# A transformer block over 512 tokens on eight cores: the products of 64 tokens from split operands to whole fp32 operands in two column halves, with 41 load buffers

## The chip, the cores and the metric

One Trainium2 chip, all 8 cores, one launch. Each core runs the same program on its own 64 of the 512 tokens (and repeats the key and value projections for all 512, so no core sends anything to another). The metric is the device time in microseconds of the slowest core. Within a core, TensorE (PE) multiplies, VectorE (DVE) and ScalarE (ACT) do elementwise work, GpSimd (POOL) does a little, and SyncE (SP) issues the DMA transfers that bring weights from HBM.

## The reference

With `D = 2048`, 512 tokens, 8 heads of 128, four pooling groups of 256, MLP width 8192:

```python
xn = rms_norm(h, g_mix_pre)
q, k, v, o, gi, gf, u = split(xn @ w_in)            # 4 x 1024, 2 x 8, 1024
q, k = silu(causal_depthwise_conv(q, k))
cell = rms_norm(mlstm_chunkwise(q, k, v, gi, log_sigmoid(gf)), g_mlstm)
mix = concat(sigmoid(o) * cell, multiscale_pool(u, w_pool, pool_scale)) @ w_out
h = h + rms_norm(mix, g_mix_post)
ff = square(relu(rms_norm(h, g_ff_pre) @ w_ff1)) @ w_ff2
h = h + rms_norm(ff, g_ff_post)
gate = sigmoid(rms_norm(h, g_ple_gate) @ w_ple_gate)
h = h + rms_norm((p @ w_ple_proj) * gate, g_ple_post)
```

Everything is float32.

## The kernel before

All weights come as one stream of 407 **units** of 512 KB, each a tile of 128 partitions x 1024 floats (two halves of 512 columns, which belong to two slices of 128 of the contraction). `UNIT_ORDER` is the order in which PE uses them: k0 and gates; a **window stage** of 24 steps with k1, v0, v1 (512 tokens) and, between them, the units of the core's own tokens (q0, q1, u0, u1, o0, o1, pool and the first ten of the output projection, `outp`); then `outp` 10 to 15, the attention output, `outh` (16 units, the other half of the output projection), `ple` (4, the embedding), `ff1` and `ff2` (128 each, in 16 chunks of 8 and 8), and `gate` (32). U_MIX, where v1 has ended, is unit 93; outh begins at 99, ple at 115, ff1 at 119, gate at 375.

SP issues the loads in unit order into raw buffers: 6 at first, 4 more when the scores are done, then two with each step of v1 up to 12, and 3 near the end of outh: 25 in all. A load into a used buffer waits until the unit there before has been split.

**Split.** PE multiplies in the fp32r format. To keep fp32 accuracy, each unit is split: ACT copies it to `wh` (fp32r, L742), DVE subtracts to get the rest, `wl` (L983). There are six pairs of wh and wl, so a unit is split at most six ahead of its use; `upto`, `after` and `lead` put these instructions among the other work of ACT and DVE, four or five units ahead of PE.

The activations of the 64 tokens are split the same way and lie side by side as 128 columns (`zst`, `mixc`, `mixp`, `xo`, `hid`, `pst`). `token_unit` (L502, L503) takes them as the stationary operand, and streams 512 columns of wh and of wl for each of the two slices: four matmuls per unit. The result has 128 rows, of which row t and row 64+t add up to token t; `turn` (L517) transposes and adds them by a multiplication with `comb`.

After the MLP and after outh, `post_norm` normalises, adds to the residual `hT` and makes `zf` in two halves; ACT and DVE then split each half into `zst`.

Of the kernel before, what the change touches and what calls it, by code (L numbers as in the profile page):

```python
# [22 lines left out]
F32 = mybir.dt.float32  # L23
# [11 lines left out]
H = 8  # L35
# [65 lines left out]
RAW, RAW_K, RAW_X, RAW_M = 6, 4, 12, 3  # L101
WS = 6
RAW_SLOTS = [(0, RAW), (UNIT["v1", 0] + RAW + WS, RAW_K)]
RAW_SLOTS += [(UNIT["v1", _j] + RAW + WS + RAW_K + 2 * _j, 2) for _j in range(RAW_X // 2)]
RAW_SLOTS += [(U_OUTH + 28, RAW_M)]
# [3 lines left out]
LEAD = 4  # L109
# [3 lines left out]
def ring(slots):  # L113

    uses, last, out = [], [], []
    for u in range(UNITS):
        for start, count in slots:
            if u == start:
                uses, last = uses + [0] * count, last + [None] * count
        slot = min(range(len(last)), key=lambda s: -1 if last[s] is None else last[s])  # L120
        out.append((slot, uses[slot], last[slot]))
        uses[slot] += 1
        last[slot] = u
    return out


RAW_RING = ring(RAW_SLOTS)
W_RING = ring([(0, WS)])


def lead(u):
    for end, start in ((U_PLE, LEAD_START), (U_GATE, LEAD), (UNITS, LEAD)):
        if u < end:
            return LEAD_LAST if end < UNITS and u >= end - 4 else start


def low_on_pool(u):

    return False


LOW_COUNT = []
_made = [0, 0]
for _u in range(UNITS):
    _made[low_on_pool(_u)] += 1
    LOW_COUNT.append(_made[low_on_pool(_u)])


def build(nc, stream, x_t, x_own, params, edge, p_t, out_t):
    ctx = ExitStack()  # L150
    with ctx:
# [7 lines left out]
        wh = sb("wh", [P, WS, 1024], F32R)  # L159
        wl = sb("wl", [P, WS, 1024], F32R)  # L160
# [7 lines left out]
        eps = sb("eps", [P, 1])  # L168
        win = sb("win", [P, NT, T])
# [9 lines left out]
        mixp = sb("mixp", [P, H, 2, T], F32R)  # L179
# [8 lines left out]
        mixc = sb("mixc", [P, H, 2, T], F32R)  # L188
        emb = sb("emb", [P, KT, T])
        cf = sb("cf", [P, H, T])  # L190
        sb("pad", [P, (64 - 4 * RAW_X - 4 - 4 - 4 - 2) * 256])
# [6 lines left out]
        xo = sb("xo", [P, KT, 2, T], F32R, heads)  # L198

        gates = ExitStack()  # L200
        with gates:
# [37 lines left out]
        raw_in = [sem(f"raw_in{s}") for s in range(RAW + RAW_K + RAW_X + RAW_M)]  # L239
        x_in = [sem(f"x_in{j}") for j in range(KT // 2)]  # L240
        names = """par_in edge_in win_in p_in own_in consts hi_ready low_dve low_pool unit_done
            xh_ready xl_ready sq_ready ssq_ready xo_ready stat_mm row_ready k_read y_ready k_done gate_sb
            gate_f gate_x gate_ln gate_rows gate_cols gate_done em_ready ts_ready own_mm own_read q_f q_done
            pool_f pool_hi pool_low mixp_f mixp_hi mixp_low o_sig sg_ready v_read_a v_read_v
            dw_arg dw_ready s_mm p_f n_mm c_sq c_var c_rs c_ready
            cell_mm cf_ready cell_hi cell_low
            y_copy_a y_copy_v y_mm y_sq yg_ready ysum_mm rowp_ready h_half z_ready z_hi z_low h_sq h_red hsum_mm
            rown_ready hs_ready hid_mm hid_f hid_hi hid_low pst_hi pst_low emb_mm emb_ready
# [3 lines left out]
        (par_in, edge_in, win_in, p_in, own_in, consts, hi_ready, low_dve, low_pool, unit_done,  # L252
# [3 lines left out]
         pool_f, pool_hi, pool_low, mixp_f, mixp_hi, mixp_low, o_sig, sg_ready, v_read_a, v_read_v,  # L256
         dw_arg, dw_ready, s_mm, p_f, n_mm, c_sq, c_var, c_rs, c_ready,
         cell_mm, cf_ready, cell_hi, cell_low,
         y_copy_a, y_copy_v, y_mm, y_sq, yg_ready, ysum_mm, rowp_ready, h_half, z_ready, z_hi, z_low, h_sq, h_red,
         hsum_mm, rown_ready, hs_ready, hid_mm, hid_f, hid_hi, hid_low, pst_hi, pst_low, emb_mm, emb_ready,  # L260
# [27 lines left out]
        def raw_of(u):  # L288
            s = RAW_RING[u][0]
            for tile, count in ((raw, RAW), (raw_k, RAW_K), (raw_x, RAW_X)):  # L290
                if s < count:
                    return tile[:, s, :]
                s -= count
            return (scratch[:, 0:1024], scratch[:, 1024:2048], ky[:, :, :].rearrange("p b s -> p (b s)"))[s]
# [7 lines left out]
        def wait_low(eng, u):  # L302

            eng.wait_ge(low_pool if low_on_pool(u) else low_dve, LOW_COUNT[u])
# [24 lines left out]
        def _(sp):  # L329
            def load(u):  # L330
                slot, use, before = RAW_RING[u]
                if before is not None:
                    wait_low(sp, before)
                elif RAW <= slot < RAW + RAW_K:
                    sp.wait_ge(s_mm, TT)
                elif slot >= RAW + RAW_K + RAW_X:
                    sp.wait_ge(unit_done, U_OUTH)
                    sp.wait_ge(cell_mm, 1)
                elif slot >= RAW + RAW_K:
                    sp.wait_ge(unit_done, UNIT["v1", (slot - RAW - RAW_K) // 2] + 1)  # L340
# [28 lines left out]
        def _(pool):  # L369
# [10 lines left out]
            for u in range(UNITS):  # L380
# [1059 lines left out]
```

## Time and profile before

| | |
|---|---|
| median of 3 runs | 790.03 us (789.69 to 791.24) |
| the profiled execution | 788.1 us |
| its slowest core, first to last instruction | 786.4 us (core 6; the others 778.9 to 784.4) |
| PE, PE weight loads, DVE, ACT busy | 700.6, 531.5, 615.2, 491.6 us |
| DMA | 219.51 MB, mean 279 GB/s |
| L983 (wl) and L742 (wh), on the chain that ended last | 19% and 2% |

The page is of the slowest core. A busy PE is one with a matmul in flight, also when it runs at the lower of its two clocks. The DMA share is that of the core's 16 DMA engines. Three stages matter: the window stage (to about 292 us), the mix, norm and embedding (to about 345 us), and MLP and gate.

### The profile page before, as it was taken

Reading aid. Unit: us, or ns where it says so; the run is one execution under the profiler, and the core shown is the slowest. Engines: PE = TensorE matmul, PEld = TensorE weight load, DVE = VectorE, ACT = ScalarE, POOL = GpSimd, SP = SyncE. Lnnn points to the kernel's source line nnn. Section 1 sums busy time; section 2 is a strip of 40 time slices with the busy share of each in tenths; the row PEclk is TensorE's granted clock in tenths of the full one; section 3 lists DMA queues with packets and bytes.
Section 4 is the critical chain, followed back from the end, with each engine's and each line's share of the span. In section 5 each row is a group of like instructions: output and inputs, shape, how many; then the busy total and the mean of one; then the engine's idle time right before and its main releaser. Section 6 shows DMA issues by size and latency. Waiting matters only on the chain.

```text
span 786.4 us, 8524 instructions; the slowest of 8 cores (778.9 to 786.4 us)
## 1 busy us (share of the span) xinstructions
PE 700.6 (89%) x3083; PEld 531.5 (68%) x3083; DVE 615.2 (78%) x701; ACT 491.6 (63%) x552; POOL 6.4 (1%) x13
## 2 busy tenths in 40 slices
PE   7999999999999999889999998688877887788896
PEld 6876788888888888766666656465554555457675
DVE  7926966965666567879999998778887878777896
ACT  6823446453444466568888877676676767675873
POOL 0100000000000000000000000000000000000000
PEclk9999999999999999899999999899899989899998
DMA  8941285497399997989999999999999999999971
GB/s 254 333 149 55 78 264 167 141 286 215 128 290 336 334 328 253 322 286 318 343 319 344 324 336 337 322 345 314 342 323 344 329 330 346 326 340 324 341 274 27
DMA packets 63657, 219.51 MB, mean 279 GB/s; under 512 B 9080, under 2 KB 9336, under 8 KB 63616
## 3 DMA queue, kind: packets, MB, share of 16 engines
q1 hardware_dynamic: 63616, 218.98, 84.8%
q8 instruction: 24, 0.39, 0.2%
q14 instruction: 17, 0.14, 0.1%
HBM read 218.42 MB, written 0.52 MB: 278 GB/s over the span
## 4 chain that ended last, share of the span: by engine, by line
PE 41%; DMA 27%; DVE 25%; ACT 3%; issue 3%; SPq 0%; ACTq 0%; DVEq 0%
DVE wl L983 19%; DMA raw_x<-stream 14%; DMA raw<-stream 8%; PE psA L400 7%; PE psA L401 7%; PE psA L402 7%; PE psB L502 3%; PE psB L503 3%; DMA scratch<-stream 2%; DMA raw_k<-stream 2%; PE psB L400 2%; ACT wh L742 2%; PE psB L401 2%; PE psB L402 2%; PE psA L627 1%
## 5 line engine op out<-in xcount | busy, mean ns | idle before, releaser
L742 ACT ACTIVATE wh<-raw 128x1024 fp32r<-128x1024 f32 x156 | 162.5, 1054 | 91.9 <-PE psA L402 42.2
L983 DVE TENSOR_TENSOR wl<-raw,wh 128x1024 fp32r<-128x1024 f32 x156 | 186.6, 1219 | 36.0 <-ACT wh L742 34.8
L983 DVE TENSOR_TENSOR wl<-raw_x,wh 128x1024 fp32r<-128x1024 f32 x158 | 188.2, 1219 | 25.5 <-ACT wh L742 25.3
L742 ACT ACTIVATE wh<-raw_x 128x1024 fp32r<-128x1024 f32 x158 | 163.6, 1053 | 47.8 <-DMA raw_x<-stream 35.7
L502 PE MATMUL psA<-wh,zst 128*128 128x512 f32 x256 | 119.8, 468 | 38.3 <-DVE wl L983 38.2
L502 PE MATMUL psB<-wh,hid 128*128 128x512 f32 x256 | 111.8, 437 | 26.4 <-DVE wl L983 25.3
L503 PE MATMUL psA<-wl,zst 128*128 128x512 f32 x256 | 111.9, 437 | 0.0
L502 PEld LDWEIGHTS psA<-wh,zst 128*128 128x128 f32 x256 | 55.2, 215 | 74.8 <-issue 44.0
L503 PE MATMUL psB<-wl,hid 128*128 128x512 f32 x256 | 101.3, 396 | 0.0
L502 PEld LDWEIGHTS psB<-wh,hid 128*128 128x128 f32 x256 | 48.4, 189 | 66.6 <-DVE wl L983 45.1
L983 DVE TENSOR_TENSOR wl<-raw_k,wh 128x1024 fp32r<-128x1024 f32 x56 | 67.2, 1220 | 9.8 <-ACT wh L742 9.4
L742 ACT ACTIVATE wh<-raw_k 128x1024 fp32r<-128x1024 f32 x56 | 58.1, 1053 | 13.9 <-DMA raw_k<-stream 10.0
L503 PEld LDWEIGHTS psA<-wl,zst 128*128 128x128 f32 x256 | 55.5, 217 | 10.6
L503 PEld LDWEIGHTS psB<-wl,hid 128*128 128x128 f32 x256 | 48.6, 190 | 6.2
L400 PE MATMUL psA<-xx,wh 128*128 128x512 f32 x128 | 50.5, 395 | 2.4 <-DVE wl L983 2.4
L402 PE MATMUL psA<-wh,xx 128*128 128x512 f32 x128 | 50.6, 396 | 0.0
L400 PE MATMUL psA<-wh,xx 128*128 128x512 f32 x128 | 50.6, 396 | 0.0
L401 PE MATMUL psA<-wl,xx 128*128 128x512 f32 x128 | 50.6, 396 | 0.0
L401 PE MATMUL psA<-xx,wh 128*128 128x512 f32 x128 | 50.5, 394 | 0.0
L402 PE MATMUL psA<-xx,wl 128*128 128x512 f32 x128 | 50.1, 391 | 0.0
L400 PEld LDWEIGHTS psA<-xx,wh 128*128 128x128 f32 x128 | 24.0, 188 | 9.4 <-DVE wl L983 3.0
L983 DVE TENSOR_TENSOR wl<-scratch,wh 128x1024 fp32r<-128x1024 f32 x24 | 28.7, 1218 | 2.2 <-ACT wh L742 2.1
(213 smaller groups left out, 953.9 us busy)
## 6 DMA issues: line engine op xcount, KB each, us to landing
raw_x<-stream SPq DMA_DIRECT2D x158, 512.0 KB, 18.4
raw<-stream SPq DMA_DIRECT2D x157, 512.0 KB, 11.7
raw_k<-stream SPq DMA_DIRECT2D x56, 512.0 KB, 18.3
scratch<-stream SPq DMA_DIRECT2D x24, 512.0 KB, 18.9
ky<-stream SPq DMA_DIRECT2D x12, 512.0 KB, 18.4
xin<-x_t SPq DMA_DIRECT2D x8, 512.0 KB, 13.4
hT<-x_own SPq DMA_DIRECT2D x1, 512.0 KB, 6.8
out_t<-hT SPq DMA_DIRECT2D x4, 128.0 KB, 2.0
```

Of the source, the lines that this page charges most:

```text
L400: pe.matmul(out, a[0], b[0], start=first, stop=False)
L401: pe.matmul(out, a[0], b[1], start=False, stop=False)
L402: return pe.matmul(out, a[1], b[0], start=False, stop=last)
L502: pe.matmul(out, st, hi_of(u)[:, S * k:S * (k + 1)], start=first and k == 0, stop=False)
L503: mm = pe.matmul(out, st, lo_of(u)[:, S * k:S * (k + 1)], start=False, stop=last and k == 1)
L627: mm = pe.matmul(psA[:, 2 * S:2 * S + T], ones[:, :], sq[:, kt, :], start=kt == 0, stop=kt == KT - 1)
L742: act.activation(hi_of(u), raw_of(u), ACT.Copy).then_inc(hi_ready, 1)
L983: dve.tensor_tensor(lo_of(u), raw_of(u), hi_of(u).bitcast(F32), ALU.subtract).then_inc(low_dve, 1)
```

## The change

- **Whole operands.** `token_unit` becomes `wide_unit`: no split. The stationary operand is the float32 activation of one slice, 128 x 64, the streamed one the raw buffer itself. The first slice's result goes to partitions 0 to 63 of the PSUM bank, the second's to 64 to 127, so the two matmuls of a unit use two halves of the array's columns. `turn` adds the halves as before. This holds for o0, o1, outp, outh, ple, ff1, ff2 and gate: 340 of 407 units. k, gates, v, q, u and pool stay split.
- The splits of activations go too: `zst`, `mixc`, `hid`, `pst` and the low half of `mixp` are no longer made. POOL makes `xo` from the input and its gains, instead of copying it.
- **Buffers.** A raw buffer of a whole unit is free when PE has used it (`unit_done`), that of a split unit when it is split. There are 41: 6, then 4 when the scores are done, 3 after the attention output (`raw_n`), 13 during v1, 3 at the end of the transposes after it, and 12 (`raw_w`) where wh and wl were, from the end of the last split unit (93) on. `ring` gives each load the buffer that is free first, by the planned places.

```diff
-def ring(slots):
+def ring(units, free_at):
+    free, uses, last, out = list(free_at), [0] * len(free_at), [None] * len(free_at), {}
+    for u in units:
+        slot = min(range(len(free)), key=lambda s: (free[s], -1 if last[s] is None else last[s]))
+        out[u] = (slot, uses[slot], last[slot])
+        uses[slot] += 1
+        last[slot] = u
+        free[slot] = u - LEAD_START + 1 if split(u) else u + 1
+    return out
...
             def load(u):
-                if before is not None:
+                if before is not None and split(before):
                     wait_low(sp, before)
+                elif before is not None:
+                    sp.wait_ge(unit_done, before + 1)
...
-            def token_unit(u, out, x, kts, first, last):
-                wait_low(pe, u)
+            def wide_unit(u, out, x, kts, first, last):
+                slot, use, _ = RAW_RING[u]
+                pe.wait_ge(raw_in[slot], 16 * (use + 1))
                 for k, kt in enumerate(kts):
-                    st = both(x, kt)
-                    pe.matmul(out, st, hi_of(u)[:, S * k:S * (k + 1)], start=first and k == 0, stop=False)
-                    mm = pe.matmul(out, st, lo_of(u)[:, S * k:S * (k + 1)], start=False, stop=last and k == 1)
+                    mm = pe.matmul(out[T * k:T * (k + 1), :], x[:, kt, :], raw_of(u)[:, S * k:S * (k + 1)],
+                                   start=first, stop=last)
                 mm.then_inc(unit_done, 1)
...
                 for b in range(2):
                     k0, k1 = 8 * b, 8 * b + 8
-                    act.wait_ge(z_ready, 2 * stage + b + 1)
-                    act.activation(zst[:, k0:k1, 0, :], zf[:, k0:k1, :], ACT.Copy).then_inc(z_hi, 1)
...
-            for u in range(UNITS):
-                if u == GATES + 1:
-                    pool.wait_ge(xh_ready, KT)
-                    pool.wait_ge(xl_ready, KT)
-                    pool.wait_ge(sq_ready, KT // 2)
-                    pool.tensor_copy(xo[:, :, :, :], xx[:, :, :, 0:T]).then_inc(xo_ready, 1)
+            pool.tensor_tensor(xo[:, :, :], xin[:, :, 0:T], gains(C_MIX_PRE, 0, KT), ALU.mult).then_inc(xo_ready, 1)
```

PE in the MLP, in a chunk's second product, before (L502 and L503 are token_unit, L517 is the turn of the next chunk's hidden tile):

```order
L502 MATMUL psB<-wh,hid 128x512 [waits low_dve]
L503 MATMUL psB<-wl,hid 128x512
L502 MATMUL psB<-wh,hid 128x512
L503 MATMUL psB<-wl,hid 128x512
L517 MATMUL psA<-comb,hs 128x64 [waits hid_f,hs_ready]
L517 MATMUL psA<-comb,hs 128x64 x3
```

The same place in the changed kernel (L506 is wide_unit, raw_w, raw_x and raw_n are raw buffers):

```order
L506 MATMUL psB<-raw_w,hr 64x512 [waits raw_in40]
L506 MATMUL psB<-raw_w,hr 64x512
L506 MATMUL psB<-raw_x,hr 64x512 [waits raw_in19]
L506 MATMUL psB<-raw_x,hr 64x512
L521 MATMUL psA<-comb,hs 128x64 [waits hid_f,hs_ready]
L521 MATMUL psA<-comb,hs 128x64 x3
```

A unit has two instructions instead of four, and waits for its load (`raw_in`) instead of for DVE.

SP about the end of the window stage, before (the row of hT stands ahead of the load of unit 121):

```order
L341 DMA raw_x<-stream 128x1024 [waits unit_done] x2
L341 DMA raw_x<-stream 128x1024 [waits low_dve]
L341 DMA raw_k<-stream 128x1024 [waits low_dve] x3
L341 DMA raw_x<-stream 128x1024 [waits low_dve] x2
L341 DMA raw<-stream 128x1024 [waits low_dve]
L341 DMA raw_x<-stream 128x1024 [waits low_dve]
L354 DMA hT<-x_own 128x1024 [waits n_mm]
```

And in the changed kernel:

```order
L349 DMA raw_x<-stream 128x1024 [waits unit_done] x2
L349 DMA raw<-stream 128x1024 [waits unit_done]
L349 DMA raw_k<-stream 128x1024 [waits unit_done]
L349 DMA raw_w<-stream 128x1024 [waits unit_done] x5
L362 DMA hT<-x_own 128x1024 [waits n_mm]
L363 DMA pin<-p_t 128x2x64
L349 DMA raw_w<-stream 128x1024 [waits unit_done] x7
L349 DMA raw_x<-stream 128x1024 [waits unit_done]
L349 DMA raw_n<-stream 128x1024 [waits n_mm] x3
```

Twelve loads in a row now go to buffers that are free once unit 92 is used; before, each of these loads waited for the split of a unit 22 to 25 places ahead of it.

DVE in the normalisation after outh, before (zf is the normalised activation, hsq its sum of squares for the next norm):

```order
L1289 TENSOR_TENSOR zf<-hT,par 128x512 [waits h_half]
L1284 TENSOR_TENSOR yg<-yg,rowp 128x512
L1277 TENSOR_TENSOR zst<-zf,zst 128x8x64 [waits z_hi,dve_chain]
L1287 TENSOR_TENSOR hT<-hT,yg 128x512
L1289 TENSOR_TENSOR zf<-hT,par 128x512 [waits h_half]
L1277 TENSOR_TENSOR zst<-zf,zst 128x8x64 [waits z_hi]
L983 TENSOR_TENSOR wl<-raw,wh 128x1024 [waits hi_ready]
L983 TENSOR_TENSOR wl<-raw_x,wh 128x1024 [waits hi_ready] x2
L983 TENSOR_TENSOR wl<-raw,wh 128x1024 [waits hi_ready]
L1296 TENSOR_REDUCE hsq<-sq 128x64 [waits h_sq]
```

And in the changed kernel:

```order
L1239 TENSOR_TENSOR zf<-hT,par 128x512 [waits h_half]
L1236 TENSOR_TENSOR yg<-yg,rowp 128x512
L1237 TENSOR_TENSOR hT<-hT,yg 128x512 [waits dve_chain]
L1239 TENSOR_TENSOR zf<-hT,par 128x512 [waits h_half]
L1244 TENSOR_REDUCE hsq<-sq 128x64 [waits h_sq]
L1221 COPY ysb<-psB 128x512 [waits y_mm,unit_done]
```

The splits of the activation and of the weights are gone from between the steps.

## Rows read from the trace of the kernel before

**Rows 1.** The view by stretches: busy time of each engine, clock, DMA share, GB/s.

```profile
core 6: us, PE busy (x) PEld busy (x) DVE busy (x) ACT busy (x) POOL busy (x), PEclk, DMA share, GB/s
40.00:224.00 184.00, 183.12 (x825) 144.84 (x823) 124.51 (x183) 79.86 (x89) 0.00 (x0) 0.99 0.56 169
224.00:300.00 76.00, 76.00 (x387) 63.59 (x386) 44.73 (x47) 37.92 (x43) 0.00 (x0) 0.98 0.99 328
300.00:312.00 12.00, 11.11 (x59) 8.81 (x58) 8.72 (x18) 8.19 (x12) 0.00 (x0) 1.00 0.62 200
312.00:340.00 28.00, 25.92 (x136) 22.31 (x136) 21.28 (x26) 15.81 (x23) 0.00 (x0) 0.88 0.99 324
340.00:356.00 16.00, 12.16 (x52) 8.96 (x51) 15.10 (x15) 10.77 (x13) 0.00 (x0) 0.89 0.76 269
356.00:480.00 124.00, 111.87 (x460) 76.51 (x458) 118.76 (x121) 101.53 (x114) 0.00 (x0) 0.99 1.00 332
480.00:708.00 228.00, 179.46 (x664) 123.58 (x664) 183.59 (x176) 159.26 (x163) 0.00 (x0) 0.91 1.00 333
708.00:762.00 54.00, 48.11 (x246) 38.47 (x247) 46.59 (x51) 39.65 (x50) 0.00 (x0) 0.94 0.99 337
762.00:764.00 2.00, 2.00 (x14) 1.79 (x13) 2.00 (x3) 1.53 (x2) 0.00 (x0) 1.00 0.21 80
```

**Rows 2.** Waits from 480 to 708 us: waiter, releaser, total us, times, longest.

```profile
ACT wh L742 <- DMA raw_x<-stream: 32.1, 61, 1.1
PE psA L502 <- DVE wl L983: 26.2, 13, 3.1
```

**Rows 3.** The page's costliest groups: the largest group of splits on DVE.

```profile
L983 DVE TENSOR_TENSOR wl<-raw_x,wh 128x1024 fp32r<-128x1024 f32 x158 | 188.2, 1219 | 25.5 <-ACT wh L742 25.3
```

**Rows 4.** Timeline (start, us, instruction): split matmuls at the full clock, then the half.

```profile
599.44 0.40 PE L503 MATMUL psB<-wl,hid 128*128 128x512 f32 x1
599.68 0.39 PE L502 MATMUL psB<-wh,hid 128*128 128x512 f32 x1
...
609.38 0.63 PE L502 MATMUL psA<-wh,zst 128*128 128x512 f32 x1
609.81 0.63 PE L503 MATMUL psA<-wl,zst 128*128 128x512 f32 x1
```

**Rows 5.** Timeline: two whole fp32 matmuls of 512 columns (x2: two records each).

```profile
70.03 1.02 PE L558 MATMUL psB<-gsb,gsel 32*8 32x512 f32 x2
70.89 0.59 PE L559 MATMUL psB<-gsb,gsel 32*8 32x512 f32 x1
```

**Rows 6.** Timeline: whole fp32 matmuls with 64 stationary columns, and their weight loads.

```profile
292.42 7.25 PE L596 MATMUL psA<-v,dw 128*64 128x129 f32 x64
...
L596 PEld LDWEIGHTS psA<-v,dw x64: 133/137/137, 292.4 to 299.3; 128*64 128x64 f32 x64
```

**Rows 7.** The chain that ended last: one turn.

```profile
767.90 0.84 PE psA L517 x8
```

**Rows 8.** DMA before the window stage's last third: a stretch, and SP's timeline.

```profile
206.00:213.00 7.00, 7.00 (x31) 5.64 (x31) 6.62 (x13) 2.96 (x3) 0.00 (x0) 1.00 0.00 1
...
215.30 7.58 SPq L341 DMA_DIRECT2D raw<-stream  x5
```

**Rows 9.** Timeline: the last matmul of the last gate unit.

```profile
774.42 0.40 PE L503 MATMUL psB<-wl,zst 128*128 128x512 f32 x1
```

**Rows 10.** Timeline: from the MLP's last unit to the first gate unit.

```profile
724.03 1.00 PE L627 MATMUL psA<-sq,ones 128*128 128x64 f32 x8
...
731.32 0.63 ACT L892 ACTIVATE zst<-zf 128x512 fp32r<-128x512 f32 x1 [1.33 <-DVE zf L1289]
...
732.79 0.50 PE L502 MATMUL psB<-wh,zst 128*128 128x512 f32 x1 [0.77 <-DVE zst L1277]
```

**Rows 11.** Timeline: outh begins; the first half of zf after it is ready.

```profile
307.53 0.50 PE L502 MATMUL psB<-wh,mixc 128*128 128x512 f32 x1 [0.26 <-DVE mixc L1254]
...
339.83 0.63 ACT L892 ACTIVATE zst<-zf 128x512 fp32r<-128x512 f32 x1 [1.31 <-DVE zf L1289]
```

More of the change, by code:

```diff
@@ L108, with split @@
 LEAD_START = WS - 1
-LEAD = 4
 LEAD_LAST = 2
-def ring(slots):
-    uses, last, out = [], [], []
-    for u in range(UNITS):
[L117 to L121, printed above, removed]
+def split(u):
+    return UNIT_ORDER[u][0] in ("k0", "k1", "v0", "v1", "q0", "q1", "u0", "u1", "pool", "gates")
+SPLIT_END = 1 + max(u for u in range(UNITS) if split(u))
+FREE_AT = [0] * RAW + [UNIT["v1", 1]] * RAW_K + [U_MIX + 2] * RAW_N
+FREE_AT += [UNIT["v1", _j // 2] + 1 for _j in range(RAW_X)] + [U_OUTH] * RAW_M + [SPLIT_END] * RAW_W
+def ring(units, free_at):
[3 more added lines that the diff above has]
+        out[u] = (slot, uses[slot], last[slot])
         uses[slot] += 1
         last[slot] = u
+        free[slot] = u - LEAD_START + 1 if split(u) else u + 1
     return out
-RAW_RING = ring(RAW_SLOTS)
-W_RING = ring([(0, WS)])
+RAW_RING = ring(range(UNITS), FREE_AT)
+W_RING = ring([_u for _u in range(UNITS) if split(_u)], [0] * WS)
 def lead(u):
[L132 to L146, printed above, removed]
+    return LEAD_LAST if u >= U_PLE - 4 else LEAD_START
+LOW_COUNT = {_u: _i + 1 for _i, _u in enumerate(W_RING)}
+HI_COUNT = LOW_COUNT
 def build(nc, stream, x_t, x_own, params, edge, p_t, out_t):
@@ L168, in build @@
         eps = sb("eps", [P, 1])
+        own = ExitStack()
+        with own:
+            xo = sb("xo", [P, KT, T], F32, own)
+        hs = sb("hs", [P, 2, S])
         win = sb("win", [P, NT, T])
@@ L289, in raw_of @@
             s = RAW_RING[u][0]
-            for tile, count in ((raw, RAW), (raw_k, RAW_K), (raw_x, RAW_X)):
+            for tile, count in ((raw, RAW), (raw_k, RAW_K), (raw_n, RAW_N), (raw_x, RAW_X)):
                 if s < count:
@@ L441, in own_unit @@
                         pe.wait_ge(xo_ready, 1)
+                if name[0] == "o":
+                    wide_unit(u, out, xo, (2 * j, 2 * j + 1), j == 0, j == 7)
+                    return
                 wait_low(pe, u)
@@ L446, in own_unit @@
                     first, last = kt == 0, kt == KT - 1
-                    if name[0] == "o":
-                        pe.matmul(out, both(xo, kt), w[0], start=first, stop=False)
-                        mm = pe.matmul(out, both(xo, kt), w[1], start=False, stop=last)
-                    else:
-                        mm = three(out, x_of(kt, 0, P), w, first, last)
+                    mm = three(out, x_of(kt, 0, P), w, first, last)
                 mm.then_inc(unit_done, 1)
@@ L732, in upto @@
             def upto(end):
-                for u in range(cursor[0], min(end, UNITS)):
+                for u in range(cursor[0], min(end, SPLIT_END)):
+                    if not split(u):
+                        continue
                     slot, use, _ = RAW_RING[u]
@@ L847, in _ @@
             o_sigmoid(0)
-            after("o1", 5)
-            act.wait_ge(mixp_f, 2)
-            act.activation(mixp[:, :, 0, :], scratch[:, 0:H * T].rearrange("p (n t) -> p n t", t=T),
-                           ACT.Copy).then_inc(mixp_hi, 1)
             own_copy("o1")
@@ L1273, in post_norm @@
                 dve.wait_ge(rowp_ready, stage + 1)
-                def low(b):
-                    k0, k1 = 8 * b, 8 * b + 8
-                    dve.wait_ge(z_hi, 2 * stage + b + 1)
-                    dve.tensor_tensor(zst[:, k0:k1, 1, :], zf[:, k0:k1, :], zst[:, k0:k1, 0, :].bitcast(F32),
-                                      ALU.subtract).then_inc(z_low, 1)
                 if stage == 0:
@@ L1290, in post_norm @@
                        .then_inc(z_ready, 1)
-                low(1)
-                upto((U_PLE, U_GATE)[stage] + 8)
                 dve.wait_ge(h_sq, 2 * stage + 2)
```

203 lines of the change are left out of this document (77 added, 126 removed).

## The prediction, made before the changed kernel ran

> **What bounds the kernel now.** Read the view by stretches first, for the DMA share beside the engines. Up to 224 us PE is always busy while DMA is at 0.56: there the multiplications of 512 tokens are the limit. From 224 us on DMA works at 0.99 to 1.00 and 328 to 337 GB/s until about 762.4 us, except in two places: 0.62 from 300 to 312 us and 0.76 from 340 to 356 us [rows 1]. So from 224 us on the end is set by the stream, however the chain of waits is coloured by wl. The waits say the same: from 480 to 708 us PE waits for DVE's wl (26.2 us ahead of ff1's units), but behind that ACT waits for loads, 32.1 us for raw_x alone [rows 2]; DVE passes on DMA's lateness. At 333 GB/s one unit of 524,288 bytes takes 1.575 us. After the last load there are 24 us more (762.4 to 786.4 us), in which DVE still splits the gate's units: these are set by DVE, 1.22 us a unit [rows 3], not by the stream.
>
> **What a unit costs on PE.** Before: four matmuls that start 0.233 us apart at the full clock (599.44, 599.68: 0.24), 0.43 at the half [rows 4], so 0.93 or 1.72 us. After: two whole fp32 matmuls of 512 columns. The trace has such: L558 has two records and the next matmul starts 0.86 us later [rows 5], 0.43 a record. Two after each other would take 1.72 us; together in two halves of the array 0.86. No row of before shows two matmuls in two column halves, so both are bounds: 0.86 and 1.72. I take 0.86, as the halves write to different partitions and hold different weights; each half's record overlaps the other half's next one. Where PE must wait for each unit's load, the last record of a unit runs alone: three record times, 1.29 us, still under 1.575.
>
> On this choice there is advice from the Trainium skill. "TensorE: Matmul & The Clock Gate", Part 3, says that tiles in different column groups run concurrently, and gives 2.38 times for three of 32 columns; at that efficiency (0.79) two halves would take 1.08 us a unit, an estimate from that page, and the sum below stays as it is. No run here shows it yet.
>
> A second rule of it speaks against the change. On weight loads: the row on the attention output shows 64 whole fp32 matmuls with 64 stationary columns in 7.25 us, 0.113 each, though their loads take 0.137 each [rows 6]; they overlap. The same page, "What overlaps and what doesn't", lets a load overlap only where the row group differs, and column halves share their rows. By the rule a unit would pay 4 x 0.137 more, 1.41 us; by the row nothing. The trace disagrees with it here, and I go by the row.
>
> **The change part by part.**
> - Window stage: 26 whole units (16 of o, 10 of outp) at 0.86 for 0.93: 2 us less at best, and 1.72 would be 26 x 0.79 = 21 us more. I take nothing. PE was the limit, so the 26 splits that leave ACT and DVE gain nothing; their cover was PE.
> - Buffers there: a split unit frees its raw buffer five units before use, a whole one only after it. With 6 buffers this shortens the reach of the loads in the last third. By the ring, when PE ends v1 unit 0 (224 us), the changed kernel has issued the loads up to 72; the old one issued five more between 215.3 and 222.9 us, the last being 74 [rows 8]. From 226 us on both are limited by the stream, so about 3 loads are behind: 3 x 1.575 = **+4.7 us** on the last load. Bounds: 0, if DVE's lateness was what stopped the old one (DMA stood still from 206 to 213 us with DVE busy 6.6 of 7 [rows 8]) and costs the new one less; 5 loads, 8 us, if the split of v1 units is late too. PE does not starve: by that ring each unit lands 8 us or more ahead of its use.
> - The two dips: (1 - 0.62) x 12 = 4.6, 0.01 x 28 = 0.3, 0.24 x 16 = 3.8: 8.7 us [rows 1]. PE stands at units 95 to 99 in the first and at 119 in the second, and 25 buffers are full. With 41, at 305 us about 122 units have landed, 23 ahead of PE, and at 332 us 137, 18 ahead: never full. So **-8.7 us**. The wait for n_mm ahead of hT on SP (unit 121) lies within loads already issued. Bounds: -8.7, and 0 if something else holds SP.
> - Last load: 762.4 - 8.7 + 4.7 = **758.4 us**.
> - The MLP then must not be slower than its stream. outh starts about 1.4 us earlier (no split of cf, which is of the size of a half of zst, 732.79 - 731.32 = 1.5 us [rows 10]), runs without waits for wl 16 x 0.86 + 6 turns and sums x 0.84 = 19 us instead of 25, and zf's first half is ready near 332 us instead of 339.8 [rows 7, 11]; PE starts ff1 there instead of at 345. A chunk of 16 units takes 13.8 + 0.84 us, 0.92 a unit: 18 units of lead are gone in 18 / (1/0.92 - 1/1.575) = 40 us, and from about 372 us PE follows the stream. So what is late next is the load. The last ff2 unit lands 32 x 1.575 = 50.4 us before the end, at 708.0.
> - Between MLP and gate: from the last ff2 matmul to zf took 7.3 us (724.03 to 731.32), then 1.5 us for zst [rows 10], now gone. The gate's first unit can run near 709.3 + 7.3 = 717 us with 5 units landed; at 0.86 PE catches up within 12 us. So all 32 gate units hide behind the stream, where DVE's 1.22 us a unit set the end before.
> - The end: last load 758.4, its unit 1.3, then the chain after the last unit, which the change leaves: from 774.8 us to 786.4, 11.6 us [rows 9]. Sum 771.3 us, that is **15.1 us less** than the span of 786.4.
> - xo on POOL needs only the input, is one POOL instruction of the first stage as before, and o0 reads it some 160 us later: nothing.
>
> The profiled execution took 788.1 us for a span of 786.4, so it would be 773.0; it lay 1.9 us under the median of the runs, 790.03. Against that median: 790.0 - 15.1 = **775 us**.
>
> **Rivals.**
> 1. *The halves do not run together* (slower). One mechanism: PE takes the second matmul only when the first is done, 1.72 us a unit, over the stream's 1.575. For it: no row shows two halves at once, and records of one stationary shape follow each other strictly. Against it: they need different array columns and PSUM partitions. Price: window 21 us; outp 4 x 0.79 = 3 and outh 7; minus 1.4: zf at 370 us instead of 339.8; MLP 256 x 1.72 + 20 x 0.84 = 457, to 827; norm 7.3; gate 32 x 1.72 + 4 = 59, to 893; end 11.6: 905, so 909 us. It decides from where a unit takes more than (708 - 332 - 17) / 256 = 1.40 us.
> 2. *They overlap partly*, about 1.5 us a unit: MLP from 341 to 742, gate to 802, end 814, with the window's 15 us 829 at worst; near 1.4 it is 780 to 790.
> 3. *The clock stays low* with matmuls that come one by one: at the half clock two halves take 1.72 us a unit. For it: 0.91 mean from 480 to 708 us, where PE waits most [rows 1]. Against it: PE at the half clock is never idle, and the rows of before show it return. If it stayed low from 332 us on, MLP 457 to 789, and 867 at the end, 870 us.
> 4. *The stream is slower*, or stalls anew in another place, so that the gain goes: 15 us over the 534 us from 224 to 758 are 2.8%, 324 GB/s instead of 333. For it: PE now reads the loaded buffers itself and up to 41 loads are queued. Against it: in before 332 to 337 GB/s held whatever the engines did. 783 to 792 us.
>
> **How the numbers follow.** Forecast 0.70 (own range 766 to 785: lag 0 to 5 loads, units of 0.86 to 1.3 us); rival 1: 0.13; rival 2: 0.06; rival 3: 0.03; rival 4: 0.08. 775 is the likeliest. The range of 765 to 800 holds the forecast, rival 4 and the mild end of rival 2; it leaves out rivals 1 and 3 and some of 2. No change means within 0.2% (788.5 to 791.6), about what a measurement of this kernel can tell. Faster: the forecast, and 0.08 of rivals 2 and 4: 0.78. Same: 0.04 of rival 4 and 2. Slower: rivals 1, 3 and the rest: 0.18.
>
> **What would show it.** Right: L506 matmuls of a unit whose pairs start about 0.43 us apart or less on average, 0.86 us a unit where loads have landed (outh, the first 40 us of the MLP); DMA share 0.99 or more from 226 us to 758, without dips at 300 and 345; L506 waiting for raw_in from 372 us on; zf to first gate matmul without zst; the last matmul of the gate within 2 us of the last landing. Wrong: starts of 0.43 us a record with no two at once and units of 1.72 us (rival 1); a granted clock near 0.5 through the MLP (rival 3); a share of 1.00 at under 328 GB/s (rival 4); the last load before 755 or after 763 us shows the lag wrongly sized; a DMA dip between 226 and 300 us shows the ring shorter than I count.

## The result

Five runs of the changed kernel took 794.67 us in the median (793.82 to 812.51; the longest is a disturbed execution and not in the ratio), five of the kernel before beside them 789.69 us (788.76 to 791.24). The ratio is 1.0061, with a 95% interval of 1.0036 to 1.0087: **slower by 0.6%**, about 5 us. Forecast were 775 us and a gain of 15. The profiled execution has a span of 792.8 us (core 5; the others 786.8 to 791.9), 6.4 more than before.

The page of the changed kernel, cut to busy times, slices and chain (a slice is 19.8 us):

```profile
PE 681.4 (86%) x3083; PEld 354.4 (45%) x3083; DVE 212.2 (27%) x338; ACT 141.2 (18%) x189; POOL 5.6 (1%) x13
PE   6789999999999999999977777787777677778985
DMA  4386146648449999999999999999999999999992
PE 50%; DMA 44%; DVE 4%; ACT 1%; issue 1%; SPq 0%; ACTq 0%; DVEq 0%
```

DVE falls from 615 to 212 us and ACT from 492 to 141, as the change says. From the thirteenth slice on the stream is full to the end: nothing is left of DVE on the chain but 4%. The loss must therefore lie before 240 us, and the first digits of DMA and PE are low. The view by stretches (columns as in [rows 1]) gives it with numbers. First the one row of the kernel before that [rows 1] lacks:

```profile
0.00:40.00 40.00, 35.77 (x165) 30.44 (x166) 34.08 (x47) 28.97 (x36) 4.68 (x11) 1.00 0.92 293
```

and the changed kernel:

```profile
0.00:40.00 40.00, 27.74 (x115) 22.85 (x116) 17.56 (x30) 15.53 (x19) 1.15 (x10) 0.94 0.38 121
40.00:224.00 184.00, 180.67 (x793) 141.29 (x794) 121.29 (x175) 79.21 (x90) 2.75 (x1) 0.97 0.56 178
224.00:300.00 76.00, 76.00 (x368) 51.14 (x366) 22.50 (x31) 15.58 (x18) 0.00 (x0) 1.00 0.92 299
300.00:312.00 12.00, 12.00 (x71) 8.68 (x68) 1.61 (x4) 1.75 (x3) 0.00 (x0) 1.00 1.00 340
340.00:356.00 16.00, 15.97 (x97) 9.03 (x98) 8.70 (x12) 2.60 (x6) 0.00 (x0) 1.00 1.01 345
480.00:708.00 228.00, 171.53 (x674) 43.04 (x670) 8.92 (x21) 5.38 (x9) 0.00 (x0) 0.96 1.01 332
776.00:778.00 2.00, 1.80 (x8) 0.33 (x8) 0.42 (x1) 0.00 (x0) 0.00 (x0) 1.00 0.29 119
```

The two dips of [rows 1] are gone (1.00 and 1.01 for 0.62 and 0.76) and the stream runs at 332 GB/s from 480 us on, as forecast. But in the first 40 us DMA has a share of 0.38 where it had 0.92, and PE has 115 matmul records where it had 165. The last load lands near 776.6 us (0.29 of the last row's two) instead of 762.4.

The bytes add up. Against the rows of before the stream is short of (293 - 121) x 40 us = 6.9 MB in the first stretch, gains (178 - 169) x 184 = 1.7 MB in the second and loses (328 - 299) x 76 = 2.2 MB in the third: 7.4 MB, 14 units or 22 us behind at 300 us. The two dips that are gone give back (340 - 200) x 12 + (345 - 269) x 16 = 2.9 MB, 8.7 us. That leaves 13.5 us, and the last load is 14.2 us later.

SP's timeline shows what holds the loads (start and length in us; `raw` is a load of the weight stream, `xin` one of x). The kernel before, two rows of it:

```profile
9.68 2.06 SPq L341 DMA_DIRECT2D raw<-stream  x1
11.78 2.81 SPq L346 DMA_DIRECT2D xin<-x_t  x2
```

The changed kernel:

```profile
1.72 0.46 SPq L349 DMA_DIRECT2D raw<-stream  x1
...
12.49 0.33 SPq L349 DMA_DIRECT2D raw<-stream  x1
...
20.74 0.33 SPq L349 DMA_DIRECT2D raw<-stream  x1
...
40.18 2.17 SPq L354 DMA_DIRECT2D xin<-x_t  x2
```

Before, six weight loads and all of x are issued by 14.6 us. Now the weight loads come 8 to 11 us apart (the next two at 30.56 and 38.82), and since the loads of x stand between them in SP's order, x is complete only after 42 us. The reason is in `ring`. A split unit u is noted as freeing its buffer at `u - LEAD_START + 1`, which is `u - 4`. For unit 0 that is -4: less than the 0 of the five buffers that nobody has used. So unit 1 also gets buffer 0, frees it at -3, and so on up to unit 4:

```
unit                     0  1  2  3  4  5  6  7  8  9
buffer, kernel before    0  1  2  3  4  5  0  1  2  3
buffer, changed kernel   0  0  0  0  0  1  2  3  4  5
```

Five loads share one buffer, and each waits until the unit before is split. The same function plans the pairs of wh and wl, so units 0 to 4 also share one pair, and a split may write a pair only when PE has used the unit there before. That second wait is the one that ends last in the trace, as ACT's rows show:

```profile
10.15 1.06 ACT L748 ACTIVATE wh<-raw 128x1024 fp32r<-128x1024 f32 x1 [1.64 <-DMA raw<-stream]
...
18.39 1.06 ACT L748 ACTIVATE wh<-raw 128x1024 fp32r<-128x1024 f32 x1 [5.02 <-PE psA L407]
```

The split of unit 1 waits 5.02 us for PE to end with unit 0, that of unit 2 6.59 us for unit 1. Loading, splitting and multiplying take turns instead of overlapping. PE's last score matmul, which marks the end of the window stage's work on the scores, came 17 us later than before (the last number of the times is its start):

```profile
L481 PE MATMUL psB<-qf,kf x64: 217/275/275, 209.8 to 242.5; 128*128 128x64 f32 x64
```

In the kernel before it started at 225.5 us. Two theories then. A: the change itself is worth what I forecast, and the slow start costs some 17 us. B: the slow start is hidden or costs little, and the whole fp32 products or the buffers give less than forecast.

### The profile page after: what moved, and what is told of

It reads as the page before. It is cut to its first block, busy times and chain, and to the rows that moved or that the text cites. A ratio compares the mean times of both kernels' runs of the same rounds, so it can differ in the third digit from the quotient of the medians.

```text
span 792.8 us, 7443 instructions; the slowest of 8 cores (786.8 to 792.8 us)
## 1 busy us (share of the span) xinstructions
PE 681.4 (86%) x3083; PEld 354.4 (45%) x3083; DVE 212.2 (27%) x338; ACT 141.2 (18%) x189; POOL 5.6 (1%) x13
## 4 chain that ended last, share of the span: by engine, by line
PE 50%; DMA 44%; DVE 4%; ACT 1%; issue 1%; SPq 0%; ACTq 0%; DVEq 0%
DMA raw_w<-stream 14%; DMA raw_x<-stream 12%; PE psB L506 12%; DMA raw<-stream 8%; PE psA L405 7%; PE psA L407 7%; PE psA L406 7%; DMA raw_k<-stream 5%; PE psA L506 3%; DMA ky<-stream 2%; DMA raw_n<-stream 2%; PE psB L405 2%; PE psA L521 2%; PE psB L407 2%; PE psB L406 2%; PE psA L527 1%
## 5 line engine op out<-in xcount | busy, mean ns | idle before, releaser
L954 DVE TENSOR_TENSOR wl<-raw,wh 128x1024 fp32r<-128x1024 f32 x60 | 70.9, 1220 | 50.1 <-ACT wh L748 49.7
L748 ACT ACTIVATE wh<-raw 128x1024 fp32r<-128x1024 f32 x60 | 62.1, 1054 | 78.8 <-DMA raw<-stream 36.0
L506 PE MATMUL psB<-raw_x,hr 128*64 128x512 f32 x160 | 43.7, 626 | 14.4 <-DMA raw_x<-stream 14.3
L506 PE MATMUL psA<-raw_x,zf 128*64 128x512 f32 x156 | 41.2, 612 | 16.5 <-DMA raw_x<-stream 16.5
L506 PE MATMUL psA<-raw_w,zf 128*64 128x512 f32 x160 | 44.0, 651 | 12.8 <-DMA raw_w<-stream 12.4
L506 PE MATMUL psB<-raw_w,hr 128*64 128x512 f32 x164 | 43.5, 618 | 10.3 <-DMA raw_w<-stream 10.0
L405 PEld LDWEIGHTS psA<-xx,wh 128*128 128x128 f32 x128 | 25.4, 198 | 21.6 <-DVE wl L954 15.2
L506 PEld LDWEIGHTS psA<-raw_x,zf 128*64 128x64 f32 x156 | 8.7, 137 | 48.7 <-DMA raw_x<-stream 40.2
L405 PEld LDWEIGHTS psA<-wh,xx 128*128 128x128 f32 x128 | 24.0, 188 | 12.7 <-issue 7.3
L506 PEld LDWEIGHTS psA<-raw_w,zf 128*64 128x64 f32 x160 | 9.4, 140 | 44.5 <-DMA raw_w<-stream 35.4
L506 PEld LDWEIGHTS psB<-raw_x,hr 128*64 128x64 f32 x160 | 8.6, 135 | 44.3 <-DMA raw_x<-stream 34.6
L406 PEld LDWEIGHTS psA<-xx,wh 128*128 128x128 f32 x128 | 25.4, 199 | 5.7
L407 PEld LDWEIGHTS psA<-xx,wl 128*128 128x128 f32 x128 | 25.1, 196 | 5.8
L506 PE MATMUL psA<-raw,zf 128*64 128x512 f32 x76 | 20.4, 613 | 8.2 <-DMA raw<-stream 8.2
```

The lines of the kernel that those rows point to most:

```text
L405: pe.matmul(out, a[0], b[0], start=first, stop=False)
L406: pe.matmul(out, a[0], b[1], start=False, stop=False)
L407: return pe.matmul(out, a[1], b[0], start=False, stop=last)
L506: mm = pe.matmul(out[T * k:T * (k + 1), :], x[:, kt, :], raw_of(u)[:, S * k:S * (k + 1)], start=first, stop=last)
L748: act.activation(hi_of(u), raw_of(u), ACT.Copy).then_inc(hi_ready, 1)
L954: dve.tensor_tensor(lo_of(u), raw_of(u), hi_of(u).bitcast(F32), ALU.subtract).then_inc(low_ready, 1)
```

## The experiments

Ratios are always to the kernel before, run on the same chip.

### The first loads in buffers of their own

```
-        free[slot] = u - LEAD_START + 1 if split(u) else u + 1
+        free[slot] = max(0, u - LEAD_START + 1) if split(u) else u + 1
```

> The changed kernel, with one difference: in the plan of buffers a split unit's buffer counts as free at place 0 at the earliest. In the changed kernel it is u - 4, which is negative for the first units, so that loads 0 to 4 all go to the same buffer, one after the other, and the input's loads queue behind them on SP. Theory A (this start is the whole miss): PE's place in the window stage moves back by the 17.0 us that lie between the ends of the last scores in the two traces (242.5 and 225.5 us); time 794.7 - 17 = 777.7 us (775 to 780), DMA share 0.9 or more in the first 40 us, last load near 759 us. Rival B (the stream or the longer hold of the window stage's buffers takes the gain): the first stage gets 17 us faster, but DMA then waits for buffers, and the time stays over 785 us.

The `max` is in the function that plans buffers and pairs, so both get places of their own.

Measured: 780.55 us (780.12 to 781.74), ratio 0.9841 [0.9824, 0.9858], 1.6% faster than the kernel before: 777.1 us on the scale of the median of 789.7, where 775 was forecast. By the two ratios one `max` gives back 17.4 us. That is the upper end: the two kernels ran on different chips, and on this one the kernel before took 793.28 us, with a lower granted clock on cores 6 and 7 (about 0.95). The medians as measured are 14.1 us apart, and on a third chip e1's ratio is 0.99 (below), which makes it 12.7. So the slow start costs 13 to 17 us. The slowest core (7), by stretches:

```profile
0.00:40.00 40.00, 34.71 (x148) 29.40 (x149) 33.99 (x46) 28.66 (x35) 3.83 (x11) 0.89 0.89 285
206.00:212.00 6.00, 6.00 (x39) 3.87 (x37) 2.54 (x5) 0.00 (x0) 0.00 (x0) 1.00 0.07 19
224.00:300.00 76.00, 76.00 (x378) 51.99 (x377) 15.93 (x21) 13.31 (x16) 0.00 (x0) 1.00 0.97 318
300.00:312.00 12.00, 11.96 (x81) 8.11 (x81) 4.12 (x14) 1.37 (x4) 0.00 (x0) 1.00 0.99 340
480.00:708.00 228.00, 165.67 (x666) 39.82 (x664) 8.49 (x20) 5.37 (x9) 0.00 (x0) 1.00 1.01 333
760.00:764.00 4.00, 4.00 (x24) 1.81 (x22) 1.28 (x3) 0.42 (x1) 0.00 (x0) 1.00 0.61 250
```

The start is back at 0.89, and the last load lands at 760 + 0.61 x 4 = 762.4 us on this core. On core 0 it is 756.9:

```profile
756.00:760.00 4.00, 3.72 (x22) 1.65 (x20) 0.50 (x2) 0.00 (x0) 0.00 (x0) 1.00 0.22 87
```

Core 7 had the lower clock in the first 40 us (0.89). 758.4 was forecast.

### The same slow start in the kernel before

```
-        slot = min(range(len(last)), key=...)
+        slot = 0 if u < 5 and len(last) == RAW else min(range(len(last)), key=...)
```

> The kernel before, with the changed kernel's plan for its first ten loads only (0 to 4 all in buffer 0). Theory A: the window stage is bound by PE, so the whole delay comes through to the end: 789.7 + 17 = 807 us (803 to 810). Rival (DMA has idle time in the window stage, in which the stream catches up, so the start costs little): 790 to 794 us; then the miss lies elsewhere.

Measured: 806.64 us (804.79 to 810.14), ratio 1.0173 [1.0137, 1.0208], so 13.7 us, less than the 17 that theory A gave and clearly not nothing. The edit, too, covers buffers and pairs, of both of which there are six at that point; the two aren't separated. DMA in the first 40 us, in the place of the old dip and after it:

```profile
0.00:40.00 40.00, 27.86 (x116) 22.64 (x117) 17.24 (x29) 15.42 (x19) 1.16 (x10) 0.91 0.38 121
300.00:312.00 12.00, 12.00 (x53) 9.66 (x52) 7.09 (x7) 4.74 (x6) 0.00 (x0) 1.00 1.01 343
312.00:340.00 28.00, 27.02 (x167) 22.61 (x165) 21.40 (x33) 19.20 (x26) 0.00 (x0) 1.00 0.80 265
```

The first row is the changed kernel's own start. The other two show that the old standstill isn't saved by being late: it has moved. The kernel before lost 4.6 us from 300 to 312 us [rows 1]; here that stretch is full, and 0.20 x 28 = 5.6 us are lost in the next one. Where the 3 us between 17 and 13.7 went, no row shows. The slow start is the cause, shown from both sides: taken out of the new kernel it gives back 13 to 17 us, put into the old one it costs 13.7.

### What removed the dips: 25 buffers instead of 41

The forecast said that the dips go because 25 buffers are full and 41 are not. So e1 again with 16 buffers never used (the three of `raw_n`, one of `raw_x`, the twelve of `raw_w`):

```
+for _s in (10, 11, 12, 25, *range(29, 41)):
+    FREE_AT[_s] = 10 ** 6
```

> As e1_first_loads, but only 25 buffers used: the 12 in place of wh and wl, the three of raw_n and the thirteenth of raw_x are left out of the plan. If the 41 buffers are what removed the dips of DMA at 300 and 345 us, they return, 8.7 us: e1 + 6 to 10 us. If it is the shorter mix and norm stage (no splits of weights and activations, outh not waiting for wl), loads need only be some 23 units ahead of PE, and the time is e1 + 0 to 2 us.

Measured: 783.71 us (782.92 to 784.42), ratio 0.9881 [0.9863, 0.99], 3.2 us more than e1 beside it.

```profile
300.00:312.00 12.00, 11.96 (x70) 5.84 (x66) 2.62 (x6) 1.14 (x3) 0.00 (x0) 1.00 0.93 296
340.00:356.00 16.00, 16.00 (x80) 6.31 (x78) 1.70 (x4) 2.63 (x6) 0.00 (x0) 0.96 0.97 310
```

With 25 buffers the stream moves 296 and 310 GB/s in the two stretches on this core (1), at e1's 333 a loss of 1.3 + 1.1 = 2.4 us, not of 8.7. On cores 4 and 7 more of the first dip is left, a share of 0.65 and 0.68. So neither expectation hit: the 16 added buffers are worth 3.2 us. What took away the rest of the dips isn't divided. The whole operands shorten this stage (no split of `cf`, `zst`, `pst`, and no waits for wl), so that PE frees buffers earlier. And the stream is further behind when it gets there: by 300 us it has moved 66.0 MB in the median of the cores, for 68.3 in the kernel before, 4 units fewer, so the buffers are less full.

### Both slices of a unit into the same half

Is it the two halves that make a unit cost 0.86 us? Here both slices go to one half, the next unit to the other:

```
-                    mm = pe.matmul(out[T * k:T * (k + 1), :], ...
+                    h = k if half is None else half
+                    mm = pe.matmul(out[T * h:T * (h + 1), :], ...
```

> As e1_first_loads, but both slices of a unit go to the same column half, and the next unit's to the other (the embedding's four units stay as they are). If halves overlap only where neighbouring instructions use different halves, then where loads have landed (outh) a unit takes three record times, 3 x 0.43 = 1.29 us, instead of 0.9; if PE reorders freely it stays at 0.9; if it could not overlap at all it would be 1.72. The total by theory A (the stream bounds the MLP, and a unit of 1.29 us is under 1.575): window stage 26 x 0.4 = 10 us longer, of which only the part before the stream saturates counts, 6 x 0.4 = 2.4 us, and up to 2 at the end: e1 + 2 to 5 us. Where PE is the bound instead: e1 + 20 us or more.

Measured: 785.66 us (784.97 to 787.61), ratio 0.9907 [0.9886, 0.9928], 5.1 us more than e1. Two neighbouring units whose loads had landed, in PE's timeline (start, length; two whole fp32 matmuls of one unit are four records):

```profile
306.66 0.59 PE L507 MATMUL psB<-raw_x,mixp 128*64 128x512 f32 x1
306.67 0.64 PE L507 MATMUL psB<-raw_k,mixp 128*64 128x512 f32 x1
307.09 0.59 PE L507 MATMUL psB<-raw_x,mixp 128*64 128x512 f32 x1
307.14 0.59 PE L507 MATMUL psB<-raw_k,mixp 128*64 128x512 f32 x1
307.52 0.59 PE L507 MATMUL psB<-raw_x,mixp 128*64 128x512 f32 x1
```

The unit in `raw_x` and the one in `raw_k` start 0.01 us apart and go on side by side, in steps of 0.43 us, so both together take 1.72 us, 0.86 each. In the program all of the first unit stands before the second: its third and fourth record (307.52 and the next, 0.43 later) start after the second unit's first. Within one half the records do follow each other, 0.43 us apart. And a unit that waits for its load takes the whole 1.72 us, as in the MLP, where PE was busy for 165.67 us with the halves inside the unit:

```profile
480.00:708.00 228.00, 226.07 (x671) 75.20 (x669) 8.50 (x20) 5.37 (x9) 0.00 (x0) 1.00 1.00 333
499.45 1.93 PE L507 MATMUL psB<-raw_x,hr 128*64 128x512 f32 x4
501.00 1.93 PE L507 MATMUL psB<-raw,hr 128*64 128x512 f32 x4
```

The units start 1.55 us apart though one takes 1.72: the next one runs in the other half. That is why 1.72 us a unit doesn't bound the MLP here, and DMA keeps its share of 1.00. In the medians of the eight cores the last load lands 3.0 us later than in e1 (760.6 for 757.6), and from there to the end it takes 3.9 us more (19.9 for 16.0); which units lose them I have not looked at.

### More early buffers, fewer split pairs

From 206 to 232 us the stream still stands or limps (0.07 in e1), and I put that down to the six buffers between it and the splits. The room for more could come from wh and wl: 8, 10 or 12 early buffers with 5, 4 or 3 pairs, so splits 4, 3 or 2 units ahead. The edit, with 8 (the loads that SP issues between those of x stay eight at most, and the `max` of e1 is in):

```
-RAW, RAW_K, RAW_N, RAW_X, RAW_M, RAW_W = 6, 4, 3, 13, 3, 12
-WS = 6
+RAW, RAW_K, RAW_N, RAW_X, RAW_M, RAW_W = 8, 4, 3, 13, 3, 10
+WS = 5
```

> On top of e1_first_loads (0.9841 of before, 777.1 us on the scale of 789.7): eight raw buffers for the first stages instead of six, five wh/wl pairs instead of six, so splits are made four units ahead instead of five; ten buffers instead of twelve in the room that the pairs leave; 41 buffers as in e1. Theory A (the end of the time is the stream; near the end of the window stage only six buffers stand between the stream and the splits, so the stream stands still there: share 0.07 from 206 to 212 us and 0.66 from 224 to 232 in e1): a whole unit frees its buffer only after it, each early buffer more lets one load more be done before 224 us, and the shorter lead of the splits one more per buffer held less long: 1 to 3 loads, 1.6 to 4.7 us less than e1, 772 to 776 us, ratio 0.978 to 0.982; DMA share over 0.30 from 206 to 212 us. Theory B (DVE's blocks of window sums, 5 to 7 us, are what stops the stream there, and with four units of lead they now also stop PE): as e1 or up to 5 us slower, PE share in the window stage under that of e1 and its last score matmul later.

> As the run before, with ten early raw buffers, four wh/wl pairs (lead 3), eight buffers in their room. Theory A: 2 to 6 loads more done before 224 us than in e1, 3 to 9 us less than e1, 768 to 774 us; with the stream at 333 GB/s from 224 us on. The floor: 219.43 MB from 224 us on at that rate. Theory B: lead 3 is 3 units of 1.9 us of PE, shorter than DVE's longest block, PE waits for wl in the window stage and the last scores end 2 to 8 us later, as e1 or slower.

> As the run before, with twelve early raw buffers, three wh/wl pairs (lead 2), six buffers in their room. Theory A: as with ten or 1 to 3 us less. Theory B: the splits come late all through the window stage, 184 us long with PE its limit: 5 to 20 us slower than e1. Between the two I expect the turn of the curve here: no better than with ten.

> The kernel of e1_first_loads once more, as the measure for the three runs beside it on the same chip: 0.984 of before, within 0.3%.

On this chip every run of the kernel before took over 802 us, its cores 6 and 7 at a granted clock of about 0.93, so no ratio is given and the comparison is among the four:

| early buffers, pairs | median | span of core 0 | PE busy, stream from 40 to 224 us, core 0 | stream from 224 to 300 us, core 0 |
|---|---|---|---|---|
| 6, 6 (e8) | 786.53 us | 774.9 | 183.1 us, 166 GB/s | 327 GB/s |
| 8, 5 (e5) | 792.16 us | 775.0 | 179.4 us, 160 GB/s | 325 GB/s |
| 10, 4 (e6) | 813.02 us | 801.8 | 167.0 us, 150 GB/s | 262 GB/s |
| 12, 3 (e7) | 833.70 us | 824.8 | 156.0 us, 133 GB/s | 212 GB/s |

Theory A of these runs falls: no row of them is faster. With 8 the median is 5.6 us longer and core 0 takes as long as with 6; with 10 and 12 all cores are slower. What waits is PE, on DVE's wl. From 40 to 224 us, core 0, first 12 buffers, then 6 (waiter, releaser, total us, times, longest):

```profile
PE psB L405 <- DVE wl L954: 20.8, 8, 5.6
PE psA L405 <- DVE wl L954: 7.0, 2, 6.5
```

```profile
PE psB L405 <- DVE wl L954: 0.6, 1, 0.6
PE psA L405 <- DVE wl L954: 0.3, 1, 0.3
```

That is 27.8 us for 0.9, and a single wait is up to 6.5 us long. Behind DVE stands ACT, which makes wh first; with 10 buffers, from 100 to 224 us:

```profile
DVE wl L954 <- ACT wh L748: 24.0, 10, 7.2
```

A lead of five units covers what the two engines do between two splits, a lead of two doesn't. The waits are a good half of the 50 us that core 0 loses with 12; the granted clock of the stretch also falls, to 0.88 from 1.00, and I have not divided the rest. Theory A was out by 30 us and more for 10 buffers: it counted buffers and left out the engines that empty them. Theory B had the cause and too little of it: 5 to 20 us for 12 buffers, where 47 were measured.

### The o product split as before

The forecast put a price on the later release of whole units in the window stage: 3 loads, 4.7 us. Here the 16 units of o are split again and multiplied in four fp32r matmuls each; the rest is e1. They are multiplied with the wrong activations, so the output isn't the reference's, and only the time is read.

```
-    return UNIT_ORDER[u][0] in ("k0", "k1", "v0", "v1", "q0", "q1", "u0", "u1", "pool", "gates")
+    return UNIT_ORDER[u][0] in ("k0", ..., "gates", "o0", "o1")
```

> On top of e1_first_loads: the 16 units of the o product are split and multiplied in four fp32r matmuls as before the change; outp and everything from the MLP on stays whole. Values of the o product are not kept: its stationary operand is the first parts of 128 tokens' x (of the last tile for o1), so the time alone is read. By its ring, 68 loads stand ahead of the first raw_x load instead of 65. Theory A (the lag of my prediction: a split unit frees its raw buffer five units early, so the whole o units cost 3 loads of 1.575 us at the end of the window stage, and the end is the stream): 2 to 3 loads earlier, 3 to 5 us less than e1, last load 3 to 5 us earlier; share from 206 to 224 us over that of e1. Theory B (the window stage's end is set by PE and DVE together, and the 16 splits take the time of DVE that the window sums need; 1.4 us more of PE): as e1 within 1 us, or up to 3 us slower, scores' last matmul 1 to 3 us later.

> The kernel of e1_first_loads, as the measure for the run beside it on the same chip: 0.984 of before, within 0.3%.

Measured: 778.78 us, ratio 0.9842 [0.9803, 0.9881], and e1's kernel beside it 782.51 us, ratio 0.99 [0.9866, 0.9934], where 0.984 within 0.3% was expected. The medians are 3.7 us apart, the ratios 4.6; the intervals overlap a little, so the size is known to a few us only. The traces agree in the mechanism. The medians of the eight spans are 773.2 and 778.2 us, those of the last landing 756.9 and 761.3. On core 0, first with o split:

```profile
40.00:224.00 184.00, 183.13 (x832) 145.28 (x830) 124.16 (x183) 80.50 (x89) 0.00 (x0) 0.99 0.55 171
224.00:232.00 8.00, 8.00 (x40) 6.56 (x39) 4.28 (x4) 2.51 (x4) 0.00 (x0) 1.00 0.97 334
754.00:758.00 4.00, 3.71 (x20) 1.53 (x20) 0.85 (x2) 0.38 (x1) 0.00 (x0) 1.00 0.39 142
```

then with o whole:

```profile
40.00:224.00 184.00, 183.13 (x827) 141.97 (x825) 113.12 (x173) 69.76 (x79) 0.00 (x0) 0.99 0.57 163
224.00:232.00 8.00, 8.00 (x42) 5.69 (x42) 2.60 (x3) 2.70 (x4) 0.00 (x0) 1.00 0.93 264
758.00:762.00 4.00, 3.67 (x20) 1.56 (x20) 1.08 (x3) 0.42 (x1) 0.00 (x0) 1.00 0.83 301
```

By 232 us the kernel with o split has moved 8 x 184 + 70 x 8 us = 2.0 MB more, 3.9 units, and its last load lands near 755.6 us, the other's near 761.3. The DMA share doesn't show this (0.55 and 0.57), the bytes do. PE is as busy in both.

So splitting o costs DVE and ACT 16 splits and gains time. A version that keeps o's values would need both parts of x for o1 while v1's buffers already take the place of x; that wasn't tried. The fastest kernel with the reference's computation is e1: 0.9841 and 0.99 of the kernel before on two chips, 777 and 782 us on its scale.

## Why the prediction was wrong

**The step that failed** is "Buffers there", in the change part by part. It took the new `ring` and read it at the end of the window stage (the loads up to 72, 3 loads of lag) and again at the dips; it never read the ring's first ten loads, nor what the same function plans for the pairs, and so took the start as unchanged, a term of nothing without a reason. Measured, it is 13 to 17 us: a share of 0.38 for 0.92 in the first 40 us, and a last load 14.2 us later than before where it was forecast 4.0 earlier. The row of the first 40 us stood in no group. The ring's key puts a negative number ahead of an unused buffer's 0, which the arithmetic `u - 4` gives at once for unit 0. The nearest rival of the forecast was rival 4, "stalls anew in another place" (0.08), but it was priced over the stretch from 224 to 758 us, and the stall is ahead of 224. The forecast's own sign for it, "a DMA dip between 226 and 300 us shows the ring shorter than I count", is there in the 0.92 from 224 to 300 us, though what was short is the ring's start.

**Two terms of the sum were mis-sized as well.** With the slow start taken out, medians over the eight cores of one execution each, on three chips (the last landing as above, from the share of the last stretch):

| | moved by 300 us | last load landed | from there to the end | span |
|---|---|---|---|---|
| kernel before | 68.3 MB | 757.8 us | 24.5 us | 784.1 us |
| e1 | 66.6 MB | 757.6 us | 16.0 us | 774.2 us |
| e1 again, third chip (e10) | 66.0 MB | 761.3 us | 16.6 us | 778.2 us |

The last load was to land 4.0 us earlier. It doesn't: it lands 0.2 us earlier in one execution and 3.5 later in the other. What the missing dips give back, the stream has lost by 300 us (1.7 and 2.3 MB, 3 to 4 units). So the whole gain of e1 is the time after the last landing, 8 us less, of the 11 that the forecast had there.

- **"The two dips", sized too large.** The 8.7 us were read on core 6, whose dips were the deepest of the eight. The same stretch on core 0 of the kernel before:

```profile
300.00:356.00 56.00, 48.32 (x259) 37.90 (x258) 50.05 (x56) 38.19 (x51) 0.00 (x0) 1.00 0.95 308
```

  The shares of the eight cores from 300 to 356 us are 0.85 (core 6) to 0.95, the median 0.935: 3.6 us.
- **"The end", sized too small.** "Its unit 1.3" for the time from the last load to the last gate matmul: on core 7 of e1 PE ends at 764.87 + 1.94 = 766.8 us, 4.4 after the last landing at 762.4, because four units and a sum of squares (1.0 us) are still to be multiplied:

```profile
761.97 1.94 PE L506 MATMUL psB<-raw_w,zf 128*64 128x512 f32 x8
763.84 1.10 PE L631 MATMUL psA<-sq,ones 128*128 128x64 f32 x8
764.87 1.94 PE L506 MATMUL psB<-raw_w,zf 128*64 128x512 f32 x8
```

  In the changed kernel it is 4.6 us, from 776.6 to 779.26 + 1.94 = 781.2.

The rest of the tail was right: 792.8 - 781.2 = 11.6 us, as worked out from [rows 9].

The sum again, on the slowest cores: 771.3 forecast; 14.2 for the slow start (last landing 776.6 for e1's 762.4); 4.0 for a last load that is late without it too (762.4 for 758.4); 3.3 for the end (4.6 for 1.3). Together 792.8 us, the measured span. As each term is a difference of landings, this divides the miss and doesn't check it.

**The other steps, one by one.**

- *A unit costs 0.86 us.* It does, 0.86 to 0.91 where the loads have landed. From outh of the changed kernel:

```profile
323.78 2.75 PE L506 MATMUL psB<-raw_x,cf 128*64 128x512 f32 x12
326.36 1.03 PE L506 MATMUL psB<-raw,cf 128*64 128x512 f32 x4
```

  323.78 to 326.36 is three units, 0.86 each; from the stage's first unit (322.02) to its second (322.93) it is 0.91. The 1.08 us that I estimated from the Trainium skill ("TensorE: Matmul & The Clock Gate", Part 3) is more than these units show. A unit that waits takes 1.08 us to the end that the profile gives, not the 1.29 of my step. Rivals 1 and 2 are out.
- *Weight loads.* A group of the changed kernel's page, the loads of 156 records:

```profile
L506 PEld LDWEIGHTS psA<-raw_x,zf 128*64 128x64 f32 x156 | 8.7, 137 | 48.7 <-DMA raw_x<-stream 40.2
```

  The loads take 137 ns, as in [rows 6], and starts of 0.86 us a unit leave no room for four of them beside the matmuls. By the rule of the Trainium skill ("TensorE: Matmul & The Clock Gate", "What overlaps and what doesn't") the estimate was 1.41 us; the trace disagrees with it here again.
- *The dips, -8.7 us.* They went, in e1 on every core, but the term was too large (above), and the reason I gave (41 buffers) bears 3.2 us, by e3; the rest is open between the shorter stage and the later stream. With 25 buffers I would have forecast no gain there.
- *The lag, +4.7 us.* Removed for o alone, it gave 3.7 to 4.6 us (e9), with the interval's width against it, and by 300 us e1's stream is 1.7 to 2.3 MB behind the kernel before, 5 to 7 us. The size holds, or is a little small.
- *PE follows the stream from 372 us.* On core 7 of e1 the first wait of a row of them is at 380.24, in the changed kernel about 393, since everything before is later. Neither changes the end.
- *The clock (rival 3).* PE's matmuls come one by one, with waits of about half a us, and the granted clock of the stretch from 480 to 708 us is 0.96 and in e1 1.00, for 0.91 before [rows 1]. The opposite of the rival: about as many records as before (674 and 666 for 664), waits shorter than the 2 us of [rows 2], and nearly the full clock.
- *The stream's rate (rival 4).* 330 to 334 GB/s from 480 to 708 us in every run, as before.
- *xo on POOL costs nothing.* POOL waits for x until 50.5 us in the changed kernel and the first o0 matmul starts at 222.2.

## What to carry to other kernels

A planner that chooses by numbers is a piece of program: when its rule changes, read every table that it makes from the first entry on, and not only at the place where the change should help; the price of its start is paid in the first slices of DMA, before any stage that a sum looks at. A late start may cost nearly its full length, as a later standstill can come later with it (e2) instead of making room. A term that is read on one core holds for that core: look at the others before it goes into the sum. And a buffer that is freed by an engine is only as good as that engine's lead: three of the experiments bought buffers with lead and lost 6 to 47 us.

## What the runs showed of the hardware

Two chains of whole fp32 matmuls in the two column halves advance together even where all four records of one stand in the program ahead of the other's first (e4: starts 0.01 us apart, then 0.43 us a step in each). Of the three values in e4's expectation, 0.9, 1.29 and 1.72 us a unit, the first is the one: 0.86 was measured. And the cores of one program differ by what happens early: with the same loads and the same rate, the last load of e1 landed at 756.9 us on core 0 and at 762.4 on core 7, whose granted clock was 0.89 in the first 40 us; that the one comes of the other wasn't tested.
